# Expert results added to rows in HBM by list DMAs instead of scattered by products

**Profiler page.** One profiled execution on the slowest core, in us unless ns is written; L12 is line 12 of the kernel. 1 busy time (PEld: TensorE's weight loads), 2 busy tenths in 40 slices (PEclk: granted clock), 3 DMA queues, 4 the chain that ended last, 5 costly groups with the idle time before them and its releaser, 6 DMA issues.

```text
span 2814.8 us, 55569 instructions
## 1 busy us (share of the span) xinstructions
PE 2560.2 (91%) x23386; PEld 1358.0 (48%) x23386; DVE 785.1 (28%) x2120; ACT 636.5 (23%) x1408; POOL 231.4 (8%) x436
## 2 busy tenths in 40 slices
PE   6968899899879999999998788998995999999998
PEld 3557776486423333333354677754853333333333
DVE  1255532152320111111134555412414011011112
ACT  3223332462301001101033232234612111100100
POOL 0022210030000000000000222100200000000000
PEclk9979999999979999999999889998998999999999
DMA  5112214102269888888531122141031889988884
GB/s 235 60 33 90 92 49 127 44 6 86 102 228 396 335 334 340 332 332 328 233 152 60 47 92 80 39 118 49 2 150 39 308 337 366 365 336 335 334 324 167
DMA packets 131821, 526.42 MB, mean 187 GB/s; under 512 B 11136, under 2 KB 15744, under 8 KB 121024
## 3 DMA queue, kind: packets, MB, share of 16 engines
q1 hardware_dynamic: 127968, 511.05, 47.7%
q0 software_dynamic: 3680, 12.85, 1.4%
HBM read 513.11 MB, written 10.75 MB: 186 GB/s over the span
## 4 chain that ended last, share of the span: by engine, by line
PE 79%; DVE 10%; SPq 3%; DMA 3%; issue 2%; ACT 1%; POOL 1%; DVEq 0%; POOLq 0%
PE psum L1165 24%; PE psum L1176 12%; PE psum L797 6%; PE psum L1097 5%; PE psum L1215 4%; PE psum L996 4%; PE psum L1061 3%; PE psum L895 3%; PE psum L1040 2%; SPq L397 2%; PE psum L1218 1%; PE psum L831 1%; PE psum L1073 1%; DVE arena L1373 1%; PE psum L885 1%
## 5 line engine op out<-in xcount | busy, mean ns | idle before, releaser
L1165 PE MATMUL psum<-arena 128*32 128x512 f32 x6144 | 700.1, 596 | 1.7 <-ACT arena L691 1.7
L1165 PEld LDWEIGHTS psum<-arena 128*32 128x32 f32 x6144 | 200.1, 111 | 455.4 <-issue 453.6
L1176 PE MATMUL psum<-arena 128*32 128x512 f32 x3072 | 364.9, 592 | 0.0
L1572 DVE TENSOR_TENSOR arena<-arena,psum 128x1024 f32<-128x1024 f32 x16 | 19.5, 1221 | 935.3 <-PE psum L1176 935.3
L1176 PEld LDWEIGHTS psum<-arena 128*32 128x32 f32 x3072 | 100.4, 110 | 229.4 <-issue 229.4
L996 PE MATMUL psum<-hT,stream 128*128 128x512 f32 (+1 forms) x640 | 176.2, 434 | 2.5 <-DMA stream<-in_w_in 2.5
L797 PE MATMUL psum<-hT,stream 128*128 128x128 f32 (+1 forms) x576 | 161.8, 442 | 4.0 <-ACT hT L552 4.0
L1097 PE MATMUL psum<-mixT,stream 128*128 128x128 f32 (+1 forms) x512 | 141.6, 435 | 0.0
L996 PEld LDWEIGHTS psum<-hT,stream 128*128 128x128 f32 x640 | 98.2, 191 | 79.4 <-issue 76.5
L1581 DVE SCALAR_TENSOR_TENSOR xT<-psum,mod,xT 128x512 f32<-128x512 f32 x128 | 95.5, 746 | 140.0 <-PE psum L1218 140.0
L1215 PE MATMUL psum<-arena 64*128 64x512 f32 x512 | 129.4, 620 | 3.6 <-issue 3.6
(11 more groups left out here) (261 smaller groups left out, 3061.8 us busy)
## 6 DMA issues: line engine op xcount, KB each, us to landing
arena<-in_w_gate SPq DMA_DIRECT2D x128, 1024.0 KB, 6.6
arena<-in_w_up SPq DMA_DIRECT2D x128, 1024.0 KB, 7.9
arena<-in_w_down SPq DMA_DIRECT2D x128, 1024.0 KB, 8.9
stream<-in_ada_w SPq DMA_DIRECT2D x32, 1024.0 KB, 4.8
stream<-in_w_in SPq DMA_DIRECT2D x24, 1024.0 KB, 4.9
arena<-in_ada_w SPq DMA_DIRECT2D x16, 1024.0 KB, 13.4
stream<-in_w_out SPq DMA_DIRECT2D x8, 1024.0 KB, 5.1
hrows<-mixT SPq DMA_DIRECT2D x10, 512.0 KB, 2.6
```

The costliest lines, as they stand in the source:

```text
L1165: mm(bank(y + e)[64 * f + 32 * i:64 * f + 32 * i + 32, :], x(k, e, i), ring[:, slots[e], kk, 512 * f:512 * f + 512], start=k == 0, stop=k ...
L1176: last = mm(bank(y_c)[32 * g:32 * g + 32, :], x_c(k, e), ring[:, slots[e], kk, 512 * f:512 * f + 512], start=k == 0, stop=k == KD - 1)
```

**Old kernel.**

| what | before |
|---|---|
| time, median of three runs | 2817.96 us |
| the profiled execution: its own time, its span | 2816.76 us, 2814.8 us |
| TensorE matmuls busy | 2560.2 us (91%) |
| VectorE busy | 785.1 us (28%) |
| ScalarE busy | 636.5 us (23%) |
| GpSimd busy | 231.4 us (8%) |
| moved by DMA | 526.42 MB, mean 187 GB/s |
| chain that ended last, TensorE's share | 79% |
| of it lines 1165 and 1176 (`product`), line 1215 (`scatter`) | 24%, 12%, 4% |

**Reference program.**

```python
def expert_choice(h, w_router, w_gate, w_up, w_down):
    b, l, _ = h.shape
    cap = EC_CAPACITY * l // N_EXPERTS          # 2 * l // 16
    aff = jax.nn.softmax((h @ w_router).astype(F32), axis=-1)
    gate, idx = lax.top_k(jnp.swapaxes(aff, 1, 2), cap)
    bi = jnp.arange(b)[:, None, None]
    xe = h[bi, idx]
    he = jax.nn.silu(jnp.einsum('becd,edf->becf', xe, w_gate)) * jnp.einsum('becd,edf->becf', xe, w_up)
    ye = jnp.einsum('becf,efd->becd', he, w_down) * gate[..., None].astype(h.dtype)
    return jnp.zeros_like(h).at[bi, idx].add(ye)
...
    return x + g2 * expert_choice(h, p['w_router'], p['w_gate'], p['w_up'], p['w_down'])
```

**Change tried.** The selection products of the first seven pairs of a layer are taken out. ScalarE scales a pair's results by their gates while it copies them out of PSUM, and GpSimd adds them to rows in HBM (`sums`, two half rows of 2 KB per token, zeroed once per layer) by indirect DMAs that accumulate: per pair two experts, one after the other, each with a list of 128 latent half rows and a list of 64 context half rows. The rows are read back into SBUF after the seventh pair, and in the `down` of the last pair TensorE transposes them in four parts (`sums_T`), which VectorE adds to xT (`add_sums`). The last pair is still scattered by products. The loops over pairs on ScalarE and VectorE are unrolled, and six VectorE instructions are added to the routing for the lists and gates.

```diff
...
+        sums = nc.dram_tensor("sums", (2 * TOK + P, 512), F32).ap()
...
+        gate_row = carve(at, PAIRS)
+        sum_at = carve(at, 2, EXPERTS)
+        sum_lat, sum_ctx = (carve(at, EXPERTS).bitcast(I32) for _ in range(2))
+        zeros = carve(at, 512)
...
+                pool.wait_ge(sem["aff_sp"], l * INCS["aff_sp"] + 1)
+                nc.gpsimd.memset(zeros, 0.0).then_inc(sem["zeros"], 1)
+                pool.wait_ge(sem["zeros"], l * INCS["zeros"] + 1)
+                nc.gpsimd.dma_start(sums[0:2 * TOK, :].rearrange("(i p) c -> p i c", p=P), zeros.unsqueeze(1).to_broadcast([P, 2 * NT, 512])).then_inc(sem["sum_zero"], 16)
+
+                def scatter(n):
+
+                    pool.wait_ge(sem["ye"], l * INCS["ye"] + n + 1)
+                    for e in range(2):
+                        x = 2 * n + e
+                        nc.gpsimd.indirect_dma_start(sums, bass.IndirectOffsetOnAxis(sum_lat[:, x:x + 1], 0), ye[:, 512 * e:512 * e + 512], None,
+                                                     compute_op=ALU.add).then_inc(sem["sum_in"], 16)
+                        nc.gpsimd.indirect_dma_start(sums, bass.IndirectOffsetOnAxis(sum_ctx[0:64, x:x + 1], 0), ye_c[64 * e:64 * e + 64, :], None,
+                                                     compute_op=ALU.add).then_inc(sem["sum_in"], 16)
+                        pool.wait_ge(sem["sum_in"], l * INCS["sum_in"] + 32 * (x + 1))
...
+                    if n == 2:
+                        pool.wait_ge(sem["sum_zero"], l * INCS["sum_zero"] + 16)
+                        pool.wait_ge(sem["sum_idx"], l * INCS["sum_idx"] + 1)
+                    if n >= 2:
+                        scatter(n - 2)
                 pool.wait_ge(sem["xg_in"], l * INCS["xg_in"] + 32 * PAIRS)
+                scatter(PAIRS - 2)
+                pool.wait_ge(sem["gather_c"], l * INCS["gather_c"] + PAIRS)
+                for i in range(NT):
+                    nc.gpsimd.dma_start(htok[:, i, :], sums[2 * P * i:2 * P * (i + 1), :].rearrange("(p f) c -> p (f c)", f=2)).then_inc(sem["sum_rows"], 16)
+                pool.wait_ge(sem["sum_rows"], l * INCS["sum_rows"] + 16 * NT)
...
                 def results(n):
                     multiplied(n, 3)
-                    nc.scalar.copy(ye_c, bank(4))
-                    nc.scalar.copy(ye, bank(2, 2)).then_inc(sem["ye"], 1)
+                    if n == PAIRS - 1:
+                        act.wait_ge(sem["sum_in"], l * INCS["sum_in"] + 64 * n)
+                        nc.scalar.copy(ye_c, bank(4))
+                        nc.scalar.copy(ye, bank(2, 2)).then_inc(sem["ye"], 1)
+                        return
+                    if n:
+                        act.wait_ge(sem["sum_in"], l * INCS["sum_in"] + 64 * n)
+                    A(ye_c, bank(4), ACT.Identity, scale=gate_row[:, n:n + 1])
+                    for e in range(2):
+                        i = A(ye[:, 512 * e:512 * e + 512], bank(2 + e), ACT.Identity, scale=gate_lat[:, e, n:n + 1])
+                    i.then_inc(sem["ye"], 1)
 
                 gathered_lat(0)
                 gathered_ctx(0)
-                with act.Fori(0, PAIRS - 1) as n:
+                act.wait_ge(sem["slots_in"], l * INCS["slots_in"] + 1)
+                for n in range(PAIRS):
                     gates(n)
-                    gathered_lat(n + 1)
+                    if n < PAIRS - 1:
+                        gathered_lat(n + 1)
                     hidden_T(n)
-                    gathered_ctx(n + 1)
+                    if n < PAIRS - 1:
+                        gathered_ctx(n + 1)
                     results(n)
-                gates(PAIRS - 1)
-                hidden_T(PAIRS - 1)
-                results(PAIRS - 1)
...
+                        if m == 2 and type(n) is int and n == PAIRS - 1:
+                            sums_T(r)
+
+                def sums_T(r):
+
+                    pe.wait_ge(sem["sum_rows"], l * INCS["sum_rows"] + 16 * NT)
+                    if r:
+                        pe.wait_ge(sem["summed"], l * INCS["summed"] + r)
+                    for j in range(2):
+                        k = 2 * r + j
+                        for i in range(NT):
+                            o = bank(6 + j)[:, P * i:P * i + P] if i < 4 else bank(5)[:, P * j:P * j + P]
+                            last = nc.tensor.transpose(o, htok[:, i, P * k:P * k + P], ident)
+                    last.then_inc(sem["sum_tp"], 1)
...
                 def scatter(n):
                     pe.wait_ge(sem["ye"], l * INCS["ye"] + n + 1)
-                    pe.wait_ge(sem["selT"], l * INCS["selT"] + n + 1)
+                    pe.wait_ge(sem["selT"], l * INCS["selT"] + 1)
+                    pe.wait_ge(sem["summed"], l * INCS["summed"] + 4)
                     for j in range(4):
                         if j >= 2:
-                            pe.wait_ge(sem["scattered"], l * INCS["scattered"] + 4 * n + j - 1)
-                        elif j == 1 and not (type(n) is int and n >= PAIRS - 2):
-                            pe.wait_ge(sem["xe_ctx"], l * INCS["xe_ctx"] + n + 3)
+                            pe.wait_ge(sem["scattered"], l * INCS["scattered"] + j - 1)
...
                     gather_lat(n + 1)
                     hidden_T(n)
                     gather_ctx(n + 1)
-                    pe.wait_ge(sem["xe_in"], l * INCS["xe_in"] + n + 2)
-                    pe.wait_ge(sem["he_t"], l * INCS["he_t"] + 3 * n + 1)
-                    scatter(n - 1)
-                    pe.wait_ge(sem["scattered"], l * INCS["scattered"] + 4 * n - 1)
                     down(n)
-                    pe.wait_ge(sem["scattered"], l * INCS["scattered"] + 4 * n)
                 gate_up(PAIRS - 1)
                 hidden_T(PAIRS - 1)
-                pe.wait_ge(sem["he_t"], l * INCS["he_t"] + 3 * (PAIRS - 1) + 1)
-                scatter(PAIRS - 2)
-                pe.wait_ge(sem["scattered"], l * INCS["scattered"] + 4 * (PAIRS - 1) - 1)
                 down(PAIRS - 1)
-                pe.wait_ge(sem["scattered"], l * INCS["scattered"] + 4 * (PAIRS - 1))
                 scatter(PAIRS - 1)
-                pe.wait_ge(sem["scattered"], l * INCS["scattered"] + 4 * PAIRS)
+                pe.wait_ge(sem["scattered"], l * INCS["scattered"] + 4)
...
+                    v(V.tensor_copy(gate_row[64 * e:64 * e + 64, :], sc[64 * e:64 * e + 64, 1, EXPERTS + e:2 * EXPERTS:2]))
+                for a, ids in enumerate((st[:, 0, 0:EXPERTS], sc[:, 0, EXPERTS:2 * EXPERTS])):
+                    (out if a else lambda _, i: v(i))("slots_in", V.tensor_scalar(sum_at[:, a, :], ids, 2.0, C("half")[:, a:a + 1], ALU.mult, ALU.add))
+                v(V.tensor_copy(sum_lat, sum_at[:, 0, :]))
+                out("sum_idx", V.tensor_copy(sum_ctx, sum_at[:, 1, :]))
...
+                def add_sums(r):
+                    dve.wait_ge(sem["sum_tp"], l * INCS["sum_tp"] + r + 1)
+                    for j in range(2):
+                        k = 2 * r + j
+                        V.scalar_tensor_tensor(xT[:, k, 0:LAT], bank(6 + j), mod[:, 40 + k, 0:1], xT[:, k, 0:LAT], ALU.mult, ALU.add)
+                        last = V.scalar_tensor_tensor(xT[:, k, LAT:TOK], bank(5)[:, CTX * j:CTX * j + CTX], mod[:, 40 + k, 1:2],
+                                                      xT[:, k, LAT:TOK], ALU.mult, ALU.add)
+                    last.then_inc(sem["summed"], 1)
+
                 def accumulate(n):
+                    dve.wait_ge(sem["summed"], l * INCS["summed"] + 4)
                     for j in range(4):
-                        dve.wait_ge(sem["scatter"], l * INCS["scatter"] + 4 * n + j + 1)
+                        dve.wait_ge(sem["scatter"], l * INCS["scatter"] + j + 1)
                         lat, ctx_bank = (2, 0) if j % 2 == 0 else (6, 5)
                         for f in range(2):
                             k = 4 * f + j
@@ -1582,20 +1644,13 @@
                             last = V.scalar_tensor_tensor(xT[:, k, LAT:TOK], bank(ctx_bank)[:, CTX * f:CTX * f + CTX], mod[:, 40 + k, 1:2],
                                                           xT[:, k, LAT:TOK], ALU.mult, ALU.add)
                         last.then_inc(sem["scattered"], 1)
-                    dve.wait_ge(sem["scattered"], l * INCS["scattered"] + 4 * (n + 1))
-
-                select_T(0)
-                hidden(0)
-                with dve.Fori(1, PAIRS - 2) as n:
+                    dve.wait_ge(sem["scattered"], l * INCS["scattered"] + 4)
+
+                select_T(PAIRS - 1)
+                for n in range(PAIRS):
                     hidden(n)
-                    accumulate(n - 1)
-                    select_T(n)
-                hidden(PAIRS - 2)
-                accumulate(PAIRS - 3)
-                select_T(PAIRS - 2)
-                hidden(PAIRS - 1)
-                accumulate(PAIRS - 2)
-                select_T(PAIRS - 1)
+                for r in range(4):
+                    add_sums(r)
                 accumulate(PAIRS - 1)
...
```

(24 more changed lines are left out.)

**Estimate beforehand.** TensorE sets the pace before; afterwards DMA needs slightly more than TensorE. Saving 142 us, less 7, 11 and 4, leaves 120 us, or 2698 us; 8 us for DMA pressure makes 2706 us, between 2685 and 2760 us.

**Outcome.** New time over old: 0.9596, so faster.

The changed kernel takes 2704.33 us (median of four runs, 2696.84 to 2707.61) against 2818.65 us for the kernel before (median of four: the three runs above and one more): a ratio of 0.9596, 95% interval 0.9566 to 0.9625. The profiled execution took 2701.58 us, its span is 2699.8 us, 115.0 us shorter than before.

A forecast was written before the change was run, and what follows sets the result against it.

The forecast's parts named there:

- The scatter stands on TensorE's own chain: Between hidden transposes and down products, seven pairs in each of two layers: removing 10.16 us a pair saves 142 us.
- The down products would wait 0.5 us a pair for ScalarE's copies: After the transposes, without the scatter, down products wait for ScalarE's copies of them: 7 us in all comes back.
- The sums' transposes and the last addition: Per layer, 40 transposes of about 5.5 us and some 2 us of addition before the last scatter: 11 and 4 us.
- The new pair presses on the DMA engines: DMA needs 68 to 70 us against a pair of about 66.7 us; the ring lends 20 us a layer; 8 us lost.
- GpSimd's lists fit in a pair: Two lists in succession, each landing in about 8 to 10 us, take 20 to 25 us of a pair.
- The strongest way to the other side: Accumulating lists hold DMA engines longer, weights arrive late: 12 us more in each of 14 pairs, giving 2874 us.

**Why the prediction was right.**

The kernel became 114 us faster because 10.14 us of selection products per pair left TensorE's path, fourteen times over (142 us), and about 27 us came back at the ends of the two layers. The forecast was 2706 us, the time 2704.33 us. Of its terms:

- *The scatter stands on TensorE's own chain, 10.16 us in 14 pairs, 142 us.* Right, and shown. The step from pair to pair fell from 76.38 to 66.24 us. With the same products put back on TensorE, unread and waited for by nobody, it rose to 76.33 us and the kernel took 2840.68 us. The additions on VectorE, the selection matrices and the unrolled loops were no part of the gain.
- *The down products would wait 0.5 us a pair for ScalarE's copies, 7 us in all.* Wrong in size: there is no gap between the last transpose and the first product (1108.49 + 0.64 = 1109.13). The gather's transposes, 0.64 us between the hidden ones and the products, are not needed for that: the last pair has none, and in the second layer its products start at 2651.11, as its hidden transposes end (2650.68 + 0.44).
- *The sums' transposes and the last addition, 11 + 4 us.* Slightly too high. From the last down products to the last scatter, the two layers grew from 22.56 us each to 29.27 and 28.23 us, 12.4 us together.
- *The new pair presses on the DMA engines; 8 us taken off.* The mechanism is right in that they are at their limit, but the term was mis-sized and its cause misplaced. It was put down to all the DMA work of a pair, weights, gathers and adds, which was to take 68 to 70 us of DMA time a pair, a little more than TensorE's step. In the middle steps that excess did not show: 26.7 MB went through in 66.24 us, at 403 GB/s, and TensorE's products did not wait. One set of adds cost nothing there: 66.24 us a step with them, 66.23 without. A second set cost 3.7 to 4.5 us a step and 2747.48 us in all, so the first had used up nearly all the room. What came late was the last pair's up weights, and that was the read-back of the sums, 2.6 MB through the same engines just then (6.6 us at the 395 GB/s that the forecast used). With the read-back left out, the last steps fell by 7.2 and 7.1 us and the kernel to 2690.64 us. So the term is 14.3 us, not 8; 11.0 us of it are TensorE's waits for up weights.
- *GpSimd's lists fit in a pair at 20 to 25 us, and the rows read back are there before the last down products.* Right. In the seventh pair of the first layer the lists took from 1265.26 to 1286.54, 21.3 us; the rows had landed by 1305.20, and the last down products began at 1314.59.
- *The strongest way to the other side: an adding list holds the engines much longer than its bytes.* It does hold them about twice as long as a gather: 4.2 us of engine time a pair for 0.8 MB, where the gathers of a pair, as many bytes, took 2.9% of 76.39 us, 2.2 us, in the kernel before. That is a little over the 2 to 4 us that the forecast counted, and far from the 12 us a pair on top of them that this way needs.

The measured terms give 142 - 12.4 - 14.3 = 115.3 us; the spans differ by 115.0 us. The terms missed, 7 us too much for the copies, 2.6 too much for the transposes and 6.3 too little for the weights, nearly cancel: the closeness of the time is partly luck.

The Trainium skill, page "DMA: Bandwidth & Descriptors", section "Issuing engines are not separate DMA queues", says that DMAs of all issuing engines run on the same 16 DMA engines and interleave. The trace agrees: GpSimd's read-back stretched the landing of SyncE's weights to 19.80 us, where the median of the pair before was 11.9 us and its longest 13.8; with the read-back left out the longest in that step was 13.7 us.

**What to carry to other kernels.**

Here the transfers that took over work from a busy engine delayed that engine in two cases only: when they went beyond what the stream had room for (the second set of adds), and when a bulk transfer stood just where the ring had no slack (the read-back). So compare the new step with bytes over the measured rate first, and then look at each bulk transfer by its place in time. Room earlier in the stream did not remove the late weights: with the products put back, the DMA share in the middle steps was 0.92, and the last steps were still 4.4 and 5.9 us longer than a middle one. A prediction that comes out within 2 us may still have terms that are off by 7.

**What the hardware showed that was not expected.**

The busy share of the DMA engines does not tell how near the limit is. Over one step, the shares of three kernels are 0.99 (no adds), 1.03 (one set) and 1.04 (two sets, late), and the time that the weights' packets took changes with the load: without adds 25.29 MB took 96.3% of 66.23 us, 63.8 us; with one set 25.14 MB took 93.5% of 66.24 us, 61.9 us; with two sets 24.93 MB took 88.4% of 69.90 us, 61.8 us. The landing times of these three do follow the load. An up piece in a middle step, KB and median us to landing, without adds, with one set, with two, and last with one set and the products put back:

```profile
arena<-in_w_up SPq DMA_DIRECT2D x8, 1024.0 KB, 5.6
```

```profile
arena<-in_w_up SPq DMA_DIRECT2D x8, 1024.0 KB, 12.8
```

```profile
arena<-in_w_up SPq DMA_DIRECT2D x8, 1024.0 KB, 14.1
```

```profile
arena<-in_w_up SPq DMA_DIRECT2D x8, 1024.0 KB, 10.2
```

The last one is a warning: there the DMA engines stand idle for part of each step (share 0.92) and no middle step waits for weights, yet a piece takes 10.2 us to land. A long landing alone does not show that the engines are at their limit.

A wait for weights also costs somewhat more than itself. Windows of the changed kernel around the late piece of the first layer, and below them one of the kernel without the read-back; the third figure from the end of a line is the granted clock:

```profile
1290.00:1298.00 8.00, 7.48 (x72) 2.38 (x68) 0.00 (x0) 0.00 (x0) 0.00 (x0) 1.00 1.03 420
1298.00:1303.62 5.62, 1.13 (x13) 0.19 (x6) 0.00 (x0) 0.00 (x0) 0.00 (x0) 0.95 1.02 416
1303.62:1309.00 5.38, 5.38 (x40) 1.69 (x44) 0.00 (x0) 0.00 (x0) 0.19 (x1) 0.74 1.03 422
```

```profile
1308.41:1314.00 5.59, 5.59 (x41) 1.43 (x44) 0.00 (x0) 0.59 (x2) 0.00 (x0) 0.75 1.03 418
```

After 4.49 us without a product the mean granted clock of the next 5.38 us is 0.74, between its two levels of 1.2 and 2.4 GHz, and the 32 products that take 3.43 us elsewhere take 5.02. Not all of this belongs to the late piece: without the read-back no product of the last pair waits for weights, and its first down products, after a wait of 2.1 us for VectorE and the hidden transposes, still run at 0.75. From the seventh pair's down products to the last scatter of the first layer the changed kernel takes 102.25 us and the one without the read-back 95.46 us; of these 6.8 us TensorE's waits for weights are 5.0.
